# Part of the weighted expert sum moved from TensorE to ScalarE and GpSimd: 30 of 128 slots per prompt tile

**Profiler page.** The page is one execution under the profiler, slowest core; times in us unless marked ns, Lnnn a source line. Parts: engine busy times, 40 slices in busy tenths (PEclk is TensorE's granted clock), DMA queues, the critical chain, the costliest instruction groups (busy, mean ns, idle before and its releaser), DMA issues.

```text
span 1987.4 us, 24191 instructions
## 1 busy us (share of the span) xinstructions
PE 1680.9 (85%) x8090; PEld 871.3 (44%) x8090; DVE 1408.4 (71%) x3119; ACT 816.3 (41%) x2304; POOL 938.9 (47%) x825
## 2 busy tenths in 40 slices
PE   8996866776777888998889999789899978999776
PEld 5862326555544333463334445334444433345331
DVE  2778734655676878767877786887778687785766
ACT  0121223434223555444455544454555444443442
POOL 3888625666403444444434444444443444434541
PEclk9998977889878899999899999889999999988988
DMA  7553221222156999999999999999999999998996
GB/s 259 163 190 122 70 85 54 82 67 76 44 216 270 402 421 419 406 405 405 410 420 400 396 405 414 417 410 399 381 422 418 396 421 410 421 396 314 422 401 264
DMA packets 103337, 620.76 MB, mean 312 GB/s; under 512 B 12100, under 2 KB 15556, under 8 KB 36272
## 3 DMA queue, kind: packets, MB, share of 16 engines
q0 software_dynamic: 85792, 580.97, 73.3%
q1 hardware_dynamic: 17424, 38.27, 5.4%
HBM read 613.53 MB, written 5.59 MB: 312 GB/s over the span
## 4 chain that ended last, share of the span: by engine, by line
PE 31%; DMA 18%; DVE 15%; ACT 3%; issue 3%; POOL 0%; POOLq 0%; ACTq 0%; DVEq 0%
PE ps L1744 22%; DMA p_ring<-in_peer_uv_dram,p_idx 17%; DVE p_ring L1981 6%; PE ps L1691 4%; PE ps L1667 2%; PE ps L1637 1%; ACT p_dg L1860 1%; DVE share L1900 1%; DMA p_ring<-in_peer_uv_dram,p_idr 1%; ACT L1854 1%; ACT p_wgt L1856 1%; PE ps L1639 1%; DVE share L1885 1%; DVE p_junk L1889 1%; DVE share L1904 1%
## 5 line engine op out<-in xcount | busy, mean ns | idle before, releaser
L1744 PE MATMUL ps<-p_ring,p_dg 128*128 128x512 f32 x2048 | 984.1, 634 | 152.5 <-ACT p_dg L1860 145.2
L1577 POOL DMA_INDIRECT p_ring<-in_peer_uv_dram,p_idx x512 | 594.1, 1160 | 811.7 <-PE ps L1744 699.6
L1981 DVE CUSTOM_DVE_ANT_0 p_ring<-p_ring,share 128x1024 f32<-128x1024 f32 x512 | 616.4, 1225 | 288.0 <-DMA p_ring<-in_peer_uv_dram,p_idx 283.2
L1744 PEld LDWEIGHTS ps<-p_ring,p_dg 128*128 128x128 f32 x2048 | 400.8, 202 | 698.6 <-issue 443.4
L1854 ACT ACTIVATE p_gel<-p_dot 128x1 f32<-128x1 f32 x512 | 103.2, 202 | 592.3 <-DVE p_dot L1981 591.2
L1860 ACT ACTIVATE p_dg<-table_long,p_wgt 128x128 f32<-128x128 f32 x512 | 205.7, 402 | 16.7
L1856 ACT ACTIVATE p_wgt<-p_gel,p_gate 128x1 f32<-128x1 f32 x512 | 150.8, 295 | 16.6
L274 PE MATMUL ps<-xT,w_ring 128*128 128x268 f32 x448 | 103.5, 394 | 9.4 <-DMA xT<-in_xT_dram 6.8
L299 PE MATMUL ps<-w_ring,xT 128*128 128x512 f32 (+1 forms) x224 | 104.3, 622 | 5.4 <-ACT kv L401 5.4
L1142 POOL TENSOR_TENSOR w_out<-w_out,share 128x512 f32<-128x512 f32 x56 | 71.7, 1280 | 64.0 <-ACT share L1039 62.9
L274 PEld LDWEIGHTS ps<-xT,w_ring 128*128 128x128 f32 x448 | 86.2, 193 | 26.8 <-issue 6.7
(11 more groups left out here) (401 smaller groups left out, 1913.5 us busy)
## 6 DMA issues: line engine op xcount, KB each, us to landing
w_ring<-in_w_in_dram SPq DMA_DIRECT2D x5, 2048.0 KB, 10.0
p_ring<-in_peer_uv_dram,p_idx POOLq DMA_INDIRECT x512, 10.1
w_out<-in_w_out_dram SPq DMA_DIRECT2D x2, 2048.0 KB, 10.7
wq<-in_pk_wq_dram SPq DMA_DIRECT2D x1, 4096.0 KB, 13.9
xT<-in_xT_dram SPq DMA_DIRECT2D x4, 536.0 KB, 6.6
kv<-in_w_in_dram SPq DMA_DIRECT2D x1, 2048.0 KB, 12.4
w_out<-q_rows POOLq DMA_DIRECT2D x8, 256.0 KB, 3.5
share<-in_x_tok_dram SPq DMA_DIRECT2D x4, 512.0 KB
```

Source lines behind the costliest of these rows:

```text
L1577: pool.indirect_dma_start(out=dst, out_offset=None, in_=io[table], in_offset=bass.IndirectOffsetOnAxis(ap=at, axis=0)).then_inc(s_to, 16)
L1744: mm = pe.matmul(acc[:, a, :], dg[:, j % DG, :], Vr[:, j % R, a * 512:(a + 1) * 512], start=(at == 0), stop=(at == SLOTS - 1), skip_group_ ...
L1981: dve.tensor_tensor_reduce(Ur[:, r, :], Ur[:, r, :], x, 1.0, 0.0, ALU.mult, ALU.add, dot[:, j % RC:j % RC + 1]).then_inc(s_dot, 1)
```

**Timings so far.**

- time, median of 3 runs: 1993.86 us (1985.11 to 1997.73)
- the profiled execution: 1989.54 us, its span 1987.4 us
- PE busy: 1680.9 us (85%)
- DVE busy: 1408.4 us (71%)
- POOL busy: 938.9 us (47%)
- ACT busy: 816.3 us (41%)
- DMA queue of the gathers: 580.97 MB, 73.3% of the span of 16 engines
- chain that ended last: PE 31%, DMA 18%, DVE 15%, ACT 3%

**Task.**

```python
def peer(x, wq, subkeys, U, V):
    ...
        top_s, sel = lax.top_k(cand_s, PK_TOPK)
        idx = jnp.take_along_axis(cand_i, sel, axis=-1)
        gate = jax.nn.softmax(top_s, axis=-1)
        act = jax.nn.gelu(jnp.einsum('thed,td->the', U[idx], xt).astype(jnp.float32), approximate=False)
        return jnp.einsum('the,thed->td', (gate * act).astype(V.dtype), V[idx])
...
    x = layer_norm(DEEP_ALPHA * x + mix, lw['ln1_w'], lw['ln1_b'])
    ch = peer(x.reshape(B * T, D_MODEL), lw['pk_wq'], lw['pk_subkeys'], lw['peer_u'], lw['peer_v'])
    x = layer_norm(DEEP_ALPHA * x + ch.reshape(B, T, D_MODEL), lw['ln2_w'], lw['ln2_b'])
```

**Patch.** In each prompt tile the slots from 8 on with j % 4 == 1 (30 of 128) get no diagonal and no matmul. ACT multiplies their V rows by the weight, in place in the ring buffer (the first of a tile into a new buffer accP, 128 x 1024). POOL adds each of the others to accP just before it issues the gather that reuses the ring buffer. At the end of a tile DVE adds accP, in one more 128 x 1024 operation, before it adds the sum from PSUM. The counts of the waits are adapted.

```diff
+        by_pool = lambda j: j < SLOTS * NT and j % SLOTS >= 8 and j % 4 == 1
...
             def group(g, index):
                 for j in range(G * g, G * g + G):
-                    if j >= R:
-                        pool.wait_ge(s_free, j - R + 1)
+                    i = j - R
+                    if i >= 0 and by_pool(i):
+                        pool.wait_ge(s_scl, pool_before[i + 1])
+                        if not first_pool(i):
+                            n = pool_before[i] - pool_before[i] // PT_SLOTS - 1
+                            if n:
+                                pool.wait_ge(s_padd, n)
+                            pool.tensor_tensor(accP[:, :], accP[:, :], Vr[:, i % R, :], ALU.add).then_inc(s_padd, 1)
+                            pool.wait_ge(s_padd, n + 1)
+                    elif i >= 0:
+                        pool.wait_ge(s_free, pe_before(i + 1))
                     row("peer_uv", ring[:, j % R, :], index(j), s_row[j % R])
...
-                    pe.wait_ge(s_dg, j + 1)
+                    if by_pool(j):
+                        continue
+                    pe.wait_ge(s_dg, pe_before(j + 1))
...
+                    if by_pool(j):
+                        if first_pool(j) and t:
+                            act.wait_ge(s_res, t)
+                        to = accP[:, :] if first_pool(j) else Vr[:, j % R, :]
+                        act.activation(to, Vr[:, j % R, :], ACT.Copy, scale=wgt[:, col]).then_inc(s_scl, 1)
+                        continue
...
+                if which and n == P:
+                    link(dve.scalar_tensor_tensor(x, xin_, ALPHA, accP[:, :], ALU.mult, ALU.add))
...
+                    dve.wait_ge(s_free, pe_before(SLOTS * (t + 1) if t < NT else SLOTS * NT + PKH))
                     if t < NT:
-                        dve.wait_ge(s_free, SLOTS * (t + 1))
-                    else:
-                        dve.wait_ge(s_free, SLOTS * NT + PKH)
+                        dve.wait_ge(s_padd, (PT_SLOTS - 1) * (t + 1))
```

More of the change, by code:

```diff
@@ L1432, in phase_peer @@
         junk = sb("junk", [P, D])
+        accP = sb("accP", [P, D])
         x1, pr = m.x1, m.pr
@@ L1471, in phase_peer @@
         wsel = sb("wsel", [P, PKH, NB])
+        by_pool = lambda j: j < SLOTS * NT and j % SLOTS >= 8 and j % 4 == 1
+        pool_before = [0]
+        for j in range(SLOTS * NT + PKH):
+            pool_before.append(pool_before[-1] + by_pool(j))
+        PT_SLOTS = pool_before[SLOTS]
+        pe_before = lambda j: j - pool_before[j]
+        first_pool = lambda j: by_pool(j) and pool_before[j] % PT_SLOTS == 0
         s_ld, s_sp, s_aff = m.s_ld, m.s_sp, m.s_aff
@@ L1501, in phase_peer @@
         s_free = sem("free")
+        s_scl, s_padd = sem("scl"), sem("padd")
         s_y, s_yo = sem("y"), sem("yo")
@@ L1740, in gather @@
                     j = SLOTS * t + at
-                    pe.wait_ge(s_dg, j + 1)
+                    if by_pool(j):
+                        continue
+                    pe.wait_ge(s_dg, pe_before(j + 1))
                     pe.wait_ge(s_row[j % R], 16 * (j // R + 1))
                     for a in range(2):
-                        mm = pe.matmul(acc[:, a, :], dg[:, j % DG, :], Vr[:, j % R, a * 512:(a + 1) * 512],
+                        mm = pe.matmul(acc[:, a, :], dg[:, pe_before(j) % DG, :], Vr[:, j % R, a * 512:(a + 1) * 512],
                                        start=(at == 0), stop=(at == SLOTS - 1), skip_group_check=True)
@@ L1857, in gather @@
                     act.wait_ge(s_w, j + 1)
-                    if j >= DG:
-                        act.wait_ge(s_free, j - DG + 1)
-                    act.activation(dg[:, j % DG, :], c("ident"), ACT.Copy, scale=wgt[:, col]).then_inc(s_dg, 1)
+                    if by_pool(j):
[4 more added lines that the diff above has]
+                        continue
+                    n = pe_before(j)
+                    if n >= DG:
+                        act.wait_ge(s_free, n - DG + 1)
+                    act.activation(dg[:, n % DG, :], c("ident"), ACT.Copy, scale=wgt[:, col]).then_inc(s_dg, 1)
             schedule(gather, finish, attend, head, prep)
@@ L1882, in spread @@
                 v = lambda j: st[0:n, which, j:j + 1]
+                if which and n == P:
+                    link(dve.scalar_tensor_tensor(x, xin_, ALPHA, accP[:, :], ALU.mult, ALU.add))
                 for a in range(2):
                     cs = slice(a * 512, (a + 1) * 512)
-                    last = dve.scalar_tensor_tensor(x[:, cs], xin_[:, cs], ALPHA, add[:, a, :], ALU.mult, ALU.add, accum_out=v(a))
+                    last = dve.scalar_tensor_tensor(x[:, cs], x[:, cs], 1.0 if which and n == P else ALPHA, add[:, a, :], ALU.mult, ALU.add,
+                                                    accum_out=v(a))
                 link(last, s_read)
```

**Estimate beforehand.** The prediction took the DMA engines' gathers to bound the kernel from about 640 us on; 20 us won, 8 us lost for later bursts and 2 us for DVE's pass gave -10 us, some 1983 us, range 1950 to 2020.

**Outcome.** The kernel now needs 3.7% more time.

The changed kernel took 2068.33 us (median of 4 runs, 2055.26 to 2075.84); beside it, the kernel before took 1994.82 us. The ratio is 1.037, 95% interval 1.0313 to 1.0426: 3.7% slower, some 74 us.

The account below looks back on a forecast made before the run.

Parts of the forecast that it names:

- That the gathers bound the stage: From about 640 us on, DMA engines bound the gathers: about 2.5 us a slot at 424 GB/s, against PE's 1.9 us.
- 20 us won: Where transfers starve beside the next tile's projections, PE sheds slot work: 20 us won of some 50 us.
- 2 us for DVE's pass: DVE's extra pass over 1,024 columns, 4 x 1.2 us, half of it hidden: 2 us lost in the sum.
- 120 x 1.9 = 230 us: PE work taken away by moving 120 of 512 slots, nearly all from stretches that DMA bounds.
- POOL's addition, 2 x 1.305 = 2.6 us: POOL's time to add 1,024 elements before it issues the gather, put at 2.6 us.
- the 1.18 us allowed: ACT's scaling of 1,024 elements, at most twice 588 ns, delaying the next diagonal by under 1 us.
- per four slots 4 x 1.16 + 2.6 = 7.2 us of 10, which fits: POOL's four gather issues plus one addition in the gather stage take 7.2 us of the 10 us available.
- 8 us lost for later bursts: Issue bursts end 1 to 2 us later, leaving fewer transfers in flight: 8 us lost where the queue runs short.
- a gain of 10 us: The forecast's sum for the whole kernel: -20 + 8 + 2 = -10 us.
- the sentence on the other side: POOL's add beside busy DVE takes 4 us or more, gathers issue late, about 2040 us; slower by over 1%: 0.2.
- the forecast's 2040 us for that case: Time if POOL's add takes 4 us or more, four slots then costing POOL 9 us; slower by over 1%: 0.2.
- PE's lower clock: Part of the 2040 us case: late gathers leave gaps in PE that lower its clock; no size of its own.

**Why the prediction was wrong.**

The forecast was 1983 us, within 1% of before; it came out at 2068 us, 3.7% slower.

**The cause.** The main cause is POOL's 116 additions. With them alone left out the changed kernel took 1973.15 us (0.9924 of before); with them alone put into the kernel before, and all slots left on PE, it took 2063.01 us (1.0368). They act in two ways. Writes that held POOL as long as the additions but read nothing from SBUF brought 1973 us to 2012.59 us (1.0126): POOL's time in front of the gathers, together with what writes hold up of DVE's small operations (36.7 us of its busy time), costs some 40 us. The rest up to 2068 us, some 50 us, comes with the additions' reads of SBUF: DVE's products with U that start during an addition stand still to its end, and their mean went from 1225 to 1405 ns and back to 1225 ns with the writes.

**That the gathers bound the stage, so that relief for PE brings little: right.** With the additions left out, PE's shorter work (480 of 2048 matmuls fewer) bought 0.8%, some 15 us, net of ACT's longer operation and DVE's extra pass. The forecast had 20 us won, less 2 us for DVE's pass. PE's own saving was smaller than forecast: 120 x 1.9 = 230 us was the estimate, and the busy time of the slots' matmuls fell by 149 us without the additions and by 122 us with them. Putting the additions alone into the kernel before cost as much as the whole change, so next to them PE's relief doesn't show.

**POOL's addition, 2 x 1.305 = 2.6 us: right in size.** It took 2.38 us. ACT's scaling took 1.15 us, under the 1.18 us allowed.

**The first step that failed: "per four slots 4 x 1.16 + 2.6 = 7.2 us of 10, which fits", and 8 us lost for later bursts.** The forecast set POOL's work on four slots, one of which brings an addition, against the 10 us that their transfers take. The sum left out the gaps: 0.30 us between two issues and 0.27 us behind an addition. With them a round in which POOL hardly waited took 8.7 us of 9.9. And an average that fits was the wrong test. POOL doesn't get its work evenly: in a round of the kernel with writes it waited 3.84 us for a buffer and then had four slots to serve in one piece. With seven buffers going round, it seems, a gather issued late lands late and is freed late. The direction, fewer transfers in flight, was right (a gather landed 9.0 us after its issue instead of 10.1 us, at a lower rate). The size was not: where the forecast had 8 us, holding POOL with writes cost about 40 us, of which an unknown part is DVE's held-up small operations.

**The second: DVE beside POOL, a term that was missing.** The sum had no price for it, and it measured some 50 us, enough by itself to turn a gain of 10 us into a loss. It appeared only in the sentence on the other side, and there mainly in the wrong direction: the addition was to grow to 4 us beside a busy DVE. It kept its 2.38 us (the longest took 2.76 us), and DVE was the one to wait: 207.5 us more busy time in the whole kernel, for 276.1 us of additions. That the forecast's 2040 us for that case lies nearest to the outcome is in part luck: late issues did cost time, but its condition, an addition of 4 us, never came about. In the gather stage of the kernel before POOL only issues, so no row of that stage showed the two side by side. The Trainium skill has the rule ("SBUF — State Buffer", section "Who interferes with whom"): a DVE instruction with two SBUF inputs contends with a GpSimd instruction that reads SBUF and not with one that only writes it, and the later one waits for the whole of the earlier. This case's traces agree for the products that reads matter and writes don't, 1405 ns beside additions and 1225 ns beside writes, and that the wait lasts to the end: 47 products were held, and each ended 1.08 to 1.09 us after an addition. They don't quite agree on the order: 20 of the 47 had begun, by the records, up to 0.59 us before the addition for which they waited.

**PE's lower clock: seen, but no cause.** The granted clock between 900 and 1800 us fell from 0.94 to 0.88. Without the additions it was 0.90, and the kernel was faster than before; with the additions alone in the kernel before it was 0.93, and the loss was the same.

**What to carry to other kernels.**

An engine that issues the transfers which bound a kernel is not free because it is half idle: count its work from the moment a buffer comes free to the last issue of the burst, gaps included, and compare that with the slack of the ring, not with the average per slot. And before giving POOL an operation that reads SBUF, look at what DVE does in that time: if it works with two SBUF inputs, the time is taken from DVE as well (some 50 us here). Relief for an engine that isn't what ends last brings little, however busy it is: PE was busy for 85% of the span, and a quarter of its slots fewer brought 15 us.

**What was unexpected of the hardware.**

- DVE is held up in more than its two-input operations. Small casts and scalar operations waited too, and some of them beside writes as well. The cast of 128x32 indices took a mean of 183 ns before, 1324 ns beside the additions, 396 ns beside the writes that replaced them; in all the writes cost DVE 36.7 us of busy time, though they left its products alone. The one-input `MAX8` was not touched: 31 of them started during an addition, and none took longer than 0.43 us. By form, the kernel after:

```profile
L1984 DVE TENSOR_TENSOR p_work<-p_sabf,table_long 128x256 f32<-128x256 f32 x64 | 45.6, 712 | 1.5
...
L1973 DVE CAST p_ixf<-p_ix 128x32 f32<-128x32 uint32 x32 | 42.4, 1324 | 1.1
...
L1944 DVE MAX8 p_tv<-p_work 128x8 f32<-128x256 f32 x32 | 13.7, 428 | 1.1
```

- The holding up goes the other way too, and it was there before the change. The gather issued behind an addition in the timeline takes 1.65 us instead of 0.94 us: it runs beside the product that has just been let go, and ends some 0.8 us after it. In the kernel before, with no addition anywhere near, 185 gathers from 640 us on take over 1.05 us, and 164 of them end 0.8 us after one of DVE's products; of the gathers that begin beside a `MAX8` or `TENSOR_REDUCE` none is that long. So the mean issue is 1160 ns, where the undisturbed ones take 0.94 us. No run isolates this.
- POOL writes 1,024 columns of fp32 in 0.97 us and 96 in 0.18 us, but needs 2.38 us to add 1,024 columns.
